# Lead-in of a two-layer decoder trunk: ten heads' weights laid anew in place of sixteen, the first head's loaded in the pair loop, and tile 0 put ahead in the last pair

## The chip, the core and the metric

The kernel runs on one core of one Trainium2 chip. The metric is the device time of one execution in microseconds (us). TensorE (PE) multiplies matrices into PSUM, VectorE (DVE), ScalarE (ACT) and GpSimd (POOL) work element by element, and SyncE (SP) issues most transfers; GpSimd issues the indirect gathers. All transfers of the core run on its 16 DMA engines.

## The reference

Two layers, each a mixer followed by a PEER channel mixer, over 512 tokens of 1024 floats:

```
h = x
layer 0: h = h + stick_breaking_attention(rmsnorm(h));  h = h + peer(rmsnorm(h))
layer 1: h = h + sliding_window_attention(rmsnorm(h));  h = h + peer(rmsnorm(h))

peer(x):   q  = x @ w_query                         # 8 heads, 2 halves of 128
           sc = q . sub_keys                        # 128 scores for each half
           16 best of each half -> 256 sums -> 16 best: numbers of 16 experts of 16384, softmax gate
           out = sum over heads and experts of gate * gelu(x . expert_u[e]) * expert_v[e]
```

For each token, head and layer, 16 rows of `expert_u` and 16 rows of `expert_v` are fetched, 4 KB each.

## The kernel before

The 512 tokens are four tiles of 128 (`TT = 4`), treated in two halves of two tiles (`NT = 2`): tiles 0 and 1, then 2 and 3. Each engine has its own instruction list, written out by hand, and engines meet at semaphores only.

**The lead-in.** Layer 0's attention for tiles 0 and 1 is a loop over 8 pairs of heads (`first_pair`, and `last_pair` for pair 7). In a pair, TensorE makes the scores (`z0`), ScalarE the two sigmoids (`gates0`), VectorE the running product and the attention weights (`stick0`), TensorE turns and applies them (`transpose0`, `apply0`) and multiplies with the output weights (`output`), and VectorE adds into `h` (`add_output`). The projections of pair i+1 are done within pair i. SP loads the weights of pair i+1 (`load_pair0`) once the same weights of pair i have been stored again in DRAM in long rows (`lay_pair0`, then `qkv_stored`); each pair it also stores keys and values (`store_kv`).

In the same loop SP lays the PEER query weights anew: `lay_peer` copies a head's 1 MB of `w_query` columns (rows of 1 KB) and its 128 KB of keys (rows of 512 B) from DRAM to DRAM, so that a later load takes 9 KB for each partition (`peer_laid`). Layer 0's eight heads are laid in the pairs, layer 1's eight behind them. In the last pair the engines also normalise and turn tiles 2 and 3 (`norm(1, 1, ...)`), for which the second half waits.

**The first unit.** After the last pair, tiles 0 and 1 are normalised for PEER (`norm_root_tiles(2)`, `norm_tiles(2, ...)`), turned, and job 0 (head 0) is done tile by tile: `query_tile`, `score_tile`, and on VectorE `choose_halves`, `choose_pairs`, `choose_experts`. Then the loop begins.

**The loop.** A unit is one head of one tile; 64 units in `ORDER` (heads 0 to 5 for the first half, 6 and 7 for both, 0 to 5 for the second, then the same for layer 1). A job is two units. Slot n computes the products of unit n on VectorE (`products`, with rows in `u_ring`), the weighted sum of unit n-1 on TensorE (`unit`, rows in `v_ring`), and chooses the experts of unit n+1. GpSimd issues 16 gathers for `u_ring` and 16 for `v_ring` in a slot; the rings have 8 places each. The weights of a job lie in one buffer, `peer_w`, so that `load_peer(job + 1)` waits until both halves of the queries of `job` are done (`pq_done`). In slot 0 TensorE first does the keys and half the queries of job 1 (`start_score`) and only then `rows(0)`, which releases `picked_rep` on VectorE and the first gather into `v_ring`.

Of the kernel before, what the change touches and what calls it, by code (L numbers as in the profile page):

```python
# [13 lines left out]
P = 128  # L14
D = 1024
# [33 lines left out]
ORDER = [(hd, 0) for hd in range(6)] + [(6, 0), (6, 1), (7, 0), (7, 1)] + [(hd, 1) for hd in range(6)]  # L49
SLOTS = 8  # L50
# [15 lines left out]
def first_tile(s):  # L66

    return NT * (s % 2)
# [45 lines left out]

def last_unit(layer, half):

    return layer * LAYER_UNITS + NT * max(j for j, (_, part) in enumerate(ORDER) if part == half) + NT - 1

# [11 lines left out]
def build(nc, x, sb_norm, sb_w_qkv, sb_w_o, sw_norm, sw_w_qkv, sw_q_gain, sw_k_gain, sw_sinks, sw_w_o,  # L130
# [6 lines left out]
    peer_laid = nc.dram_tensor("peer_laid", (JOBS // 2, P, D * 2 + 2 * P), F32, kind="Internal").ap()  # L137
    kv_kept = nc.dram_tensor("kv_kept", (PAIRS, P, 2, NS), F32, kind="Internal").ap()

    with ExitStack() as ctx:  # L140
# [14 lines left out]
        rstd = sb("rstd", [P, NT])  # L155

# [204 lines left out]
        def _(sp):  # L361
# [11 lines left out]
            def lay_peer(layer, hd):  # L373
                to, (w_from, keys_from) = peer_laid[PEER_HEADS * layer + hd], peer_source(layer, hd)
# [3 lines left out]
            def load_peer(job):  # L378
# [3 lines left out]
                if job < 2:  # L382
# [67 lines left out]
            for i in range(PAIRS):  # L450
# [11 lines left out]
            load_peer(0)  # L462
# [4 lines left out]
            for hd in range(PEER_HEADS):  # L467
                lay_peer(1, hd)
# [41 lines left out]
        def _(pool):  # L510
# [45 lines left out]

            for n in range(ALL_UNITS + 1):
# [18 lines left out]
        def _(act):  # L576
# [12 lines left out]
            def norm_root_tiles(m):  # L589

                for n in range(NT):
# [10 lines left out]
            def norm_copies(m, x_to, tiles=range(NT), banks=(z_own, t_own)):  # L602

                for n in tiles:
                    for b, bank in enumerate(banks):
                        act.wait_ge(xT_done, 2 * (NT * m + n) + b + 1)
                        act.activation(x_to[:, 4 * b:4 * b + 4, n * P:(n + 1) * P],  # L607
                                       bank[:].rearrange("p (k s) -> p k s", k=4), ACT.Copy).then_inc(xT_ready, 1)
# [154 lines left out]
            def last_pair(i):  # L763
# [3 lines left out]
                norm_copies(1, xT[1], [0], (qk_bank, vo_bank))  # L767
                copy_attnT0(0, i, 0)
                copy_attnT0(0, i, 1)
                gates0(0, i, 2)  # L770
                gates0(0, i, 3)
                norm_copies(1, xT[1], [1], (qk_bank, vo_bank))
# [851 lines left out]
```

## Time and profile before

| what | value |
|---|---|
| runs of the kernel before | median 3119.79 us of 3 (3114.43 to 3121.3) |
| profiled execution | 3116.83 us, span 3115.1 us |
| TensorE busy | 2459.0 us (79%) |
| VectorE busy | 2326.9 us (75%) |
| ScalarE busy | 632.5 us (20%) |
| GpSimd busy | 1964.8 us (63%) |
| DMA | 1205.44 MB, mean 387 GB/s |

The rows further below come from the page of this one execution and from queries of its trace. A timeline row has the start in us, the duration in us, the engine (SPq and the like for an engine's DMA queue), the line, the operation, what is written and read, the count, and in brackets the idle time ahead and what ended it. Instructions of one row overlap, so that a row of x32 lasts less than 32 durations.

### The profile page before, as it was taken

The numbers are of one execution on the slowest core, as the hardware profiler recorded it, in microseconds if no ns is written. First come the engines' busy times: TensorE is split into PE (matmuls) and PEld (weight loads), VectorE is DVE, ScalarE is ACT, GpSimd is POOL, SyncE is SP. The second block draws the span as 40 slices with busy tenths as digits, with TensorE's granted clock in tenths as the row PEclk, the third lists the DMA queues.
The fourth block names the chain that finished last, engine by engine and source line by source line (L and its number), as shares of the span: only waits on it lengthen the run. The fifth ranks groups of instructions, "written<-read, shape, count | busy, mean of one in ns | idle before, by whom it ended". The sixth has DMA issues, their size and how long they took to land.

```text
span 3115.1 us, 31035 instructions
## 1 busy us (share of the span) xinstructions
PE 2459.0 (79%) x9168; PEld 1050.8 (34%) x9168; DVE 2326.9 (75%) x5659; ACT 632.5 (20%) x2156; POOL 1964.8 (63%) x2114
## 2 busy tenths in 40 slices
PE   8937888897777788788777878888777777778777
PEld 6634354453122233233322323433322222222211
DVE  2348877788777778888877878878877777777774
ACT  2312221323011122212311222222211011110111
POOL 1126766567777766576676666665677766677775
PEclk9968999999999999899999989999899999999999
DMA  9889999999999999999999999999999999999999
GB/s 290 276 295 391 406 409 392 390 392 396 410 409 410 409 403 345 393 404 393 384 409 410 402 360 365 401 402 352 357 409 409 410 410 410 410 409 408 407 397 346
DMA packets 378421, 1205.44 MB, mean 387 GB/s; under 512 B 37008, under 2 KB 96912, under 8 KB 374928
## 3 DMA queue, kind: packets, MB, share of 16 engines
q0 software_dynamic: 294912, 1073.87, 87.6%
q1 hardware_dynamic: 83344, 129.59, 12.2%
q8 instruction: 77, 1.26, 0.2%
q14 instruction: 88, 0.72, 0.1%
HBM read 1186.54 MB, written 35.65 MB: 392 GB/s over the span
## 4 chain that ended last, share of the span: by engine, by line
DMA 27%; PE 26%; DVE 25%; POOL 11%; issue 9%; SPq 1%; ACT 1%; DVEq 0%; ACTq 0%; POOLq 0%
DMA u_ring<-in_peer_u,expert 18%; PE acc L1087 11%; DVE u_ring L1471 9%; DMA v_ring<-in_peer_v,row_expert 7%; POOL v_ring L552 6%; POOL u_ring L552 5%; PE qk_bank L877 4%; PE vo_bank L884 1%; DVE h L1324 1%; DVE h L1479 1%; PE vo_bank L1018 1%; PE z_bank L930 1%; SPq L376 1%; PE vo_bank L957 1%; DVE x_cur L1467 1%
## 5 line engine op out<-in xcount | busy, mean ns | idle before, releaser
L1087 PE MATMUL acc<-v_ring,weight 128*32 128x512 f32 x4096 | 1539.2, 638 | 363.1 <-DMA v_ring<-in_peer_v,row_expert 307.0
L1471 DVE CUSTOM_DVE_ANT_0 u_ring<-u_ring,x_cur 128x1024 f32<-128x1024 f32 x1024 | 1226.1, 1218 | 398.6 <-DMA u_ring<-in_peer_u,expert 383.8
L552 POOL DMA_INDIRECT v_ring<-in_peer_v,row_expert x1024 | 972.9, 950 | 618.4 <-PE acc L1087 347.5
L552 POOL DMA_INDIRECT u_ring<-in_peer_u,expert x1024 | 974.6, 952 | 381.5 <-issue 265.4
L1087 PEld LDWEIGHTS acc<-v_ring,weight 128*32 128x32 f32 x4096 | 332.9, 114 | 1354.5 <-DMA v_ring<-in_peer_v,row_expert 697.9
L877 PE MATMUL qk_bank<-xT,peer_w 128*128 128x256 f32 x992 | 229.0, 385 | 0.0
L739 ACT ACTIVATE weight<-row_mask,row_coef 128x32 f32<-128x32 f32 x1024 | 224.1, 307 | 2.2
L877 PEld LDWEIGHTS qk_bank<-xT,peer_w 128*128 128x128 f32 x992 | 185.4, 192 | 48.4 <-issue 25.1
L722 ACT ACTIVATE gelu_exp<-g 128x16 f32<-128x16 f32 x64 | 13.6, 213 | 922.1 <-DVE g L1488 922.1
L1479 DVE TENSOR_TENSOR h<-acc,h 128x512 f32<-128x512 f32 x128 | 82.0, 682 | 38.4 <-PE acc L1087 38.4
L548 POOL TENSOR_SCALAR_AFFINE_SELECT work<-work 128x128 f32<-128x128 f32 x32 | 13.6, 438 | 137.1 <-ACT work L634 136.8
L729 ACT ACTIVATE row_expert<-t_bank 128x16 uint32<-128x16 f32 x64 | 11.8, 184 | 381.7 <-PE t_bank L1074 381.7
L1007 PE MATMUL t_bank<-ident,work 128*128 128x128 f32 x112 | 24.6, 349 | 78.0 <-DVE work L1398 78.0
L1471 DVE DVE_READ_ACCUMULATOR2_ANT hid<- 128x1 f32 x1024 | 84.7, 83 | 0.0
L1324 DVE TENSOR_TENSOR h<-z_bank,h 128x512 f32<-128x512 f32 x24 | 16.6, 692 | 86.2 <-PE t_bank L898 86.2
L1467 DVE COPY x_cur<-xn 128x1024 f32<-128x1024 f32 x64 | 78.5, 1227 | 0.1
L884 PE MATMUL vo_bank<-w_v,xT 128*128 128x128 f32 x640 | 77.0, 277 | 0.0
L884 PEld LDWEIGHTS vo_bank<-w_v,xT 128*128 128x128 f32 x640 | 74.2, 192 | 5.0 <-issue 4.6
L1069 PE MATMUL t_bank<-octet_is,coef_rep 128*128 128x16 f32 x128 | 23.2, 257 | 58.7 <-DVE coef_rep L1503 58.7
L977 PEld LDWEIGHTS qk_bank<-w_queries,xT 128*128 128x128 f32 x512 | 58.4, 192 | 13.4 <-issue 13.4
L877 PE MATMUL qk_bank<-xT,w_queries 128*128 128x256 f32 x256 | 60.7, 391 | 1.0 <-ACT xT L607 0.7
L977 PE MATMUL qk_bank<-w_queries,xT 128*128 128x128 f32 x512 | 61.4, 278 | 0.0
(214 smaller groups left out, 2463.6 us busy)
## 6 DMA issues: line engine op xcount, KB each, us to landing
peer_w<-peer_laid SPq DMA_DIRECT2D x26, 1152.0 KB, 8.4
peer_laid<-in_peer_w_query SPq DMA_DIRECT2D x16, 1024.0 KB, 7.8
u_ring<-in_peer_u,expert POOLq DMA_INDIRECT x1024, 13.6
v_ring<-in_peer_v,row_expert POOLq DMA_INDIRECT x1024, 13.6
wo<-in_sb_w_o SPq DMA_DIRECT2D x16, 512.0 KB, 5.6
w_queries<-in_sw_w_qkv SPq DMA_DIRECT2D x4, 2048.0 KB, 32.4
wo<-in_sw_w_o SPq DMA_DIRECT2D x32, 256.0 KB
w_queries<-in_sb_w_qkv SPq DMA_DIRECT2D x8, 512.0 KB, 5.0
```

What stands on the lines that cost most here:

```text
L376: sp.dma_start(to[:, 2 * D:].rearrange("p (a c) -> p a c", a=2), keys_from).then_inc(peer_stored, 16)
L552: pool.indirect_dma_start(ring[:, slot, :], None, table.rearrange("l e d -> (l e) d"), bass.IndirectOffsetOnAxis(ap=rows, axis=0), element ...
L739: act.activation(weight[:, o, :], row_mask[:, o % GROUPS, :], ACT.Copy, scale=row_coef[:, o:o + 1]).then_inc(weight_ready, 1)
L877: ins = pe.matmul(dst, w[:, k, :], x_in[:, k, :], start=(k == 0), stop=(k == KC - 1))
L884: ins = pe.matmul(dst[:, n * P:(n + 1) * P], x_in[:, k, n * P:(n + 1) * P], w[:, k, :], start=(k == 0), stop=(k == KC - 1))
L930: scores0 = pe.matmul(z[:, 0:(t + 1) * P], qT_sets[b][rows, n * P:(n + 1) * P], kT_sets[b][rows, 0:(t + 1) * P], start=True, stop=(p == 0) ...
L977: ins = pe.matmul(qk_bank[:, n * P:(n + 1) * P].rearrange("p (a c) -> p a c", a=2), xT[p % 2][:, k, n * P:(n + 1) * P], heads[:, k, :, i - ...
L1087: ins = pe.matmul(acc[c][g * GROUP_ROWS:(g + 1) * GROUP_ROWS, :], weight[:, octet_of(k), :], v_ring[:, k % SLOTS, c * BANK:(c + 1) * BANK] ...
L1324: ins = dve.tensor_tensor(part, banks[c], part, ALU.add)
L1467: step(dve.tensor_copy(x_cur[:], xn[:, tile_of(n), :]))
L1471: dve.tensor_tensor_reduce(row, row, x_cur[:], 1.0, 0.0, ALU.mult, ALU.add, hid[:, n % 2, k:k + 1]).then_inc(u_slots_free, 1)
L1479: ins = dve.tensor_tensor(part, acc[c][:], part, ALU.add)
```

## The change

- **Laying.** A list `LAID` names ten heads: heads 2 to 5 of layer 0 and 0 to 5 of layer 1. One is laid in each pair, two behind the loop. The other heads (0, 1, 6 and 7 of layer 0, 6 and 7 of layer 1) are always loaded directly from the inputs, in two transfers; heads 0 and 1 of layer 0 twice.
- **The first load.** `load_peer(0)` and the gain row of the PEER norm are issued in pair 4 of the loop, in place of behind it.
- **The last pair.** Tile 0 goes ahead: its output, addition, norm, turning and queries. Tiles 2 and 3 are normalised after tile 0 and turned after its queries, tile 1 last.
- **GpSimd** waits, ahead of its first gather, until all kept keys and values are stored, as `u_ring` holds the sets of odd pairs.

SP's queue in pair 4, from the output weights on. Before:

```order
L418 DMA wo<-in_sb_w_o 128x1024 [waits wo_done]
L440 DMA kv_kept<-kv_mem 128x256 [waits proj_copied]
L441 DMA kv_kept<-kv_mem 128x256
L375 DMA peer_laid<-in_peer_w_query 128x8x256
L376 DMA peer_laid<-in_peer_sub_keys 128x2x128
L401 DMA qkv_laid<-w_queries 128x1024 [waits w_q_landed]
```

The same place of the change:

```order
L426 DMA wo<-in_sb_w_o 128x1024 [waits wo_done]
L448 DMA kv_kept<-kv_mem 128x256 [waits proj_copied]
L449 DMA kv_kept<-kv_mem 128x256
L392 DMA peer_w<-in_peer_w_query 128x8x256 [waits pq_done]
L393 DMA peer_w<-in_peer_sub_keys 128x2x128
L466 DMA gain_b<-in_ffn_norm 128x1024
L383 DMA peer_laid<-in_peer_w_query 128x8x256
L384 DMA peer_laid<-in_peer_sub_keys 128x2x128
L409 DMA qkv_laid<-w_queries 128x1024 [waits w_q_landed]
```

Three transfers now stand between the keys' store and the laying; the store of the pair's query weights comes after them.

SP's queue where job 1's weights are loaded, behind the pair loop. Before, with the last of the eight layings of layer 1 at the head:

```order
L375 DMA peer_laid<-in_peer_w_query 128x8x256
L376 DMA peer_laid<-in_peer_sub_keys 128x2x128
L384 DMA peer_w<-in_peer_w_query 128x8x256 [waits pq_done]
L385 DMA peer_w<-in_peer_sub_keys 128x2x128
L471 DMA gain_b<-in_sw_norm 128x1024 [waits xn_ready]
L389 DMA peer_w<-peer_laid 128x2304 [waits peer_stored,pq_done]
```

The same place of the change:

```order
L420 DMA kv_mem<-kv_kept 128x256 [waits o_done]
L421 DMA kv_mem<-kv_kept 128x256
L426 DMA wo<-in_sb_w_o 128x1024 [waits wo_done]
L392 DMA peer_w<-in_peer_w_query 128x8x256 [waits pq_done]
L393 DMA peer_w<-in_peer_sub_keys 128x2x128
L480 DMA gain_b<-in_sw_norm 128x1024 [waits xn_ready]
L397 DMA peer_w<-peer_laid 128x2304 [waits peer_stored,pq_done]
```

Job 1's weights follow the output weights directly; no laying stands between them.

VectorE in the last pair, from the last scan's product to the norm of tile 0 (`work` holds the attention weights; `qk_bank`, `vo_bank`, `x_cur` and `acc` the outputs). Before:

```order
L1341 TENSOR_TENSOR work<-work 128x256
L1324 TENSOR_TENSOR h<-qk_bank,h 128x512
L1324 TENSOR_TENSOR h<-vo_bank,h 128x512
L1324 TENSOR_TENSOR h<-x_cur,h 128x512
L1324 TENSOR_TENSOR h<-acc,h 128x512
L1308 ISA
L1311 RECIPROCAL rstd<-root 128x1
L1315 SCALAR_TENSOR_TENSOR xn<-h,rstd,gain_b 128x1024
```

The same place of the change, from tile 0's addition on:

```order
L1339 TENSOR_TENSOR h<-qk_bank,h 128x512
L1339 TENSOR_TENSOR h<-vo_bank,h 128x512
L1348 SCALAR_TENSOR_TENSOR work<-work,later 128x256
L1356 TENSOR_TENSOR work<-work 128x256
L1326 ISA
L1327 RECIPROCAL rstd<-root 128x1
L1330 SCALAR_TENSOR_TENSOR xn<-h,rstd,gain_b 128x1024
L1553 SCALAR_TENSOR_TENSOR xn<-h,rstd_last,gain_b 128x1024 x2
L1339 TENSOR_TENSOR h<-x_cur,h 128x512
L1339 TENSOR_TENSOR h<-acc,h 128x512
```

Tile 0's addition and norm stand ahead of tile 1's addition, and the two norms of tiles 2 and 3 (x2) between them; before, those two stood ahead of the pair's first scan.

The diff, cut to its core:

```diff
+LAID = [(0, hd) for hd in range(2, 6)] + [(1, hd) for hd in range(6)]
...
-            def lay_peer(layer, hd):
-                to, (w_from, keys_from) = peer_laid[PEER_HEADS * layer + hd], peer_source(layer, hd)
+            def lay_peer(k):
+                to, (w_from, keys_from) = peer_laid[k], peer_source(*LAID[k])
...
-                if job < 2:
+                if (layer, hd) not in LAID:
                     w_from, keys_from = peer_source(layer, hd)
                     sp.dma_start(w_pq, w_from).then_inc(wpq_landed, 16)
                     sp.dma_start(keys, keys_from).then_inc(wpq_landed, 16)
                 else:
                     if job == 2:
-                        sp.wait_ge(peer_stored, 32 * (JOBS // 2))
-                    sp.dma_start(peer_w[:], peer_laid[PEER_HEADS * layer + hd]).then_inc(wpq_landed, 16)
+                        sp.wait_ge(peer_stored, 32 * len(LAID))
+                    sp.dma_start(peer_w[:], peer_laid[LAID.index((layer, hd))]).then_inc(wpq_landed, 16)
...
                 store_kv(i, i % 2)
-                lay_peer(0, i)
+                if i == PAIRS // 2:
+                    load_peer(0)
+                    sp.dma_start(gain_b[:, 1, :], ffn_norm[0:1, :].broadcast_to([P, D])).then_inc(peer_gain_landed, 16)
+                lay_peer(i)
+            for k in range(PAIRS, len(LAID)):
+                lay_peer(k)
             sp.wait_ge(kv_stored, 32 * PAIRS + CREDIT)
-            sp.dma_start(gain_b[:, 1, :], ffn_norm[0:1, :].broadcast_to([P, D])).then_inc(peer_gain_landed, 16)
...
-            load_peer(0)
             sp.wait_ge(proj_done, PROJ * PAIRS + PROJ)
             load_pair_again(0)
             load_kept(1, 0)
             load_wo0(1, 0)
-            for hd in range(PEER_HEADS):
-                lay_peer(1, hd)
             load_peer(1)
...
+            pool.wait_ge(kv_stored, 32 * PAIRS + CREDIT)
             for n in range(ALL_UNITS + 1):
...
             def last_pair(i, b):
-                z0(0, i, 0, b)
-                z0(0, i, 1, b)
-                norm(1, 1, [0], (qk_bank, vo_bank))
+                for u in range(STEPS):
+                    z0(0, i, u, b)
                 pe.wait_ge(h_added, i * NT + CREDIT)
                 transpose0(0, i, 0)
                 transpose0(0, i, 1)
-                z0(0, i, 2, b)
-                z0(0, i, 3, b)
-                norm(1, 1, [1], (qk_bank, vo_bank))
                 apply0(0, i, [0, 1], b)
-                pe.wait_ge(xT_ready, 2 * NT * 2)
                 output(0, i, 0, out_banks(i)[0])
                 transpose0(0, i, 2)
                 transpose0(0, i, 3)
                 apply0(0, i, [2, 3], b)
+                turn(NT, 0)
+                pe.wait_ge(h_added, i * NT + 1 + CREDIT)
+                keys_T(0)
                 output(0, i, 1, out_banks(i)[1])
+                pe.wait_ge(xT_ready, 2 * (NT + 1))
+                query_tile(0, 0)
+                query_tile(1, 0).then_inc(first_pq_done, 1)
+                turn(NT + 1, NT)
+                pe.wait_ge(keysT_ready, 1)
+                pe.wait_ge(first_pqT_ready, 1)
+                score_tile(0).then_inc(first_score_done, 1)
+                turn(NT + 2, NT + 1)
+                turn(NT + 3, 1)
+                pe.wait_ge(xT_ready, 2 * 3 * NT)
+                query_tile(0, 1).then_inc(pq_done, 1)
+                query_tile(1, 1).then_inc(pq_done, 1)
...
+            last = PAIRS - 1
+            for u in range(STEPS - 1):
+                stick0(0, last, u)
+            add_output(0, last, 0, out_banks(last)[0])
+            stick0(0, last, STEPS - 1)
+            norm_tile(2, 0, 1, peer_gain_landed)
+            for n in range(NT):
+                dve.scalar_tensor_tensor(out=xn[:, NT + n, :], in0=h[:, NT + n, :], scalar=rstd_last[:, n:n + 1],
+                                         in1=gain_b[:, 0, :], op0=ALU.mult, op1=ALU.mult).then_inc(xn_ready, 1)
+            add_output(0, last, 1, out_banks(last)[1])
+            norm_tile(2, 1, 1, peer_gain_landed)
```

`turn(at, t)` turns tile `t` in eight transposes into two PSUM banks, which ScalarE copies (`copy_turned`). ScalarE's list for the last pair is in the same new order, with the table for the square root loaded inside the pair.

## Rows read from the trace of the kernel before

**Rows 1.** The page's DMA queues: packets, MB, share of 16 engines over the span.

```profile
q0 software_dynamic: 294912, 1073.87, 87.6%
q1 hardware_dynamic: 83344, 129.59, 12.2%
```

**Rows 2.** Stretches of two slots: busy us, granted clock, DMA share, GB/s.

```profile
898.60:940.30 41.70, 30.86 (x73) 7.29 (x72) 32.62 (x84) 4.61 (x22) 29.11 (x32) 0.92 1.03 409
940.30:984.20 43.90, 35.16 (x110) 13.22 (x109) 31.96 (x79) 5.25 (x22) 33.22 (x36) 1.00 1.02 410
```

**Rows 3.** Timeline from the first experts to the eighth product.

```profile
185.33 0.17 DVE L1455 SCALAR_TENSOR_TENSOR expert<-picked 128x16 uint32<-128x16 f32 x1
...
185.79 1.09 POOL L552 DMA_INDIRECT u_ring<-in_peer_u,expert  x1 [30.25 <-DVE expert L1455]
...
195.77 9.11 SPq L384 DMA_DIRECT2D peer_w<-in_peer_w_query  x1
196.28 1.22 DVE L1471 CUSTOM_DVE_ANT_0 u_ring<-u_ring,x_cur 128x1024 f32<-128x1024 f32 x1 [9.29 <-DMA u_ring<-in_peer_u,expert]
...
214.93 0.17 DVE L1455 SCALAR_TENSOR_TENSOR expert<-picked 128x16 uint32<-128x16 f32 x1
...
222.35 0.66 PE L1027 MATMUL vo_bank<-ident,peer_w 128*128 128x128 f32 x2 [40.67 <-DMA peer_w<-in_peer_sub_keys]
...
229.31 1.21 DVE L1471 CUSTOM_DVE_ANT_0 u_ring<-u_ring,x_cur 128x1024 f32<-128x1024 f32 x1
```

**Rows 4.** A stretch ahead of the eighth product, columns as in rows 2.

```profile
216.00:232.00 16.00, 9.65 (x37) 8.27 (x38) 3.03 (x6) 0.46 (x2) 0.94 (x1) 0.65 0.20 72
```

**Rows 5.** The tile u_ring from 140 to 300 us: its gathers' landing times.

```profile
DMA to landing us min/median/max: 3.8/8.9/13.2
```

**Rows 6.** Direct loads issued from 151 to 155 and 195 to 206: us to landing.

```profile
peer_w<-in_peer_w_query SPq DMA_DIRECT2D x1, 1024.0 KB, 7.7
...
peer_w<-in_peer_w_query SPq DMA_DIRECT2D x1, 1024.0 KB, 21.7
```

**Rows 7.** SP's queue from 163 to 185, 157 to 160, 940 to 984.

```profile
q1 hardware_dynamic: 7247, 7.56, 104.9%
...
q1 hardware_dynamic: 1055, 0.83, 86.6%
...
q1 hardware_dynamic: 144, 1.18, 6.5%
```

**Rows 8.** Timeline of SP: the query weights of pair 6.

```profile
105.99 0.38 SPq L396 DMA_DIRECT2D w_queries<-in_sb_w_qkv  x1
```

**Rows 9.** DMA issues from 20 to 140 us: the loads of query weights.

```profile
w_queries<-in_sb_w_qkv SPq DMA_DIRECT2D x6, 512.0 KB, 5.0
```

**Rows 10.** The chain of work from 100 to 116 us: the query projection of pair 6.

```profile
112.03 3.65 PE qk_bank L877 x16
```

**Rows 11.** Timeline of the last pair and of job 0.

```profile
148.17 2.48 DVE L1304 SCALAR_TENSOR_TENSOR xn<-h,rstd,gain_b 128x1024 f32<-128x1024 f32 x2
...
150.56 0.42 DVE L1333 TENSOR_TENSOR_SCAN work<-work,later 128x128 f32<-128x128 f32 x1
...
153.73 1.11 PE L870 MATMUL qk_bank<-ident,xn 128*128 128x128 f32 x4
...
158.60 0.69 DVE L1324 TENSOR_TENSOR h<-qk_bank,h 128x512 f32<-128x512 f32 x1 [1.62 <-PE vo_bank L898]
...
163.93 1.06 ACT L596 ACTIVATE xn<-h 128x1024 f32<-128x1024 f32 x1 [0.52 <-DVE h L1324]
...
165.34 0.79 PE L870 MATMUL z_bank<-ident,xn 128*128 128x128 f32 x4 [0.95 <-DVE xn L1315]
...
165.64 1.28 DVE L1315 SCALAR_TENSOR_TENSOR xn<-h,rstd,gain_b 128x1024 f32<-128x1024 f32 x1
...
167.67 6.15 PE L1061 MATMUL qk_bank<-xT,peer_w 128*128 128x128 f32 x32 [0.69 <-ACT xT L607]
...
176.60 3.84 PE L1061 MATMUL qk_bank<-xT,peer_w 128*128 128x128 f32 x32 [1.45 <-ACT xT L607]
```

More of the change, by code:

```diff
@@ L112, in loads_to, with pieces_to @@
     return sum(new_weights(j) for j in range(job + 1))
+def pieces_to(job):
+    return sum(new_weights(j) * (1 if job_of(j)[:2] in LAID else 2) for j in range(job + 1))
 def last_unit(layer, half):
@@ L587, in norm_roots, with norm_root_tiles @@
                 act.activation(root[:], sumsq[:], ACT.Sqrt, bias=eps[:], scale=1.0 / D).then_inc(root_ready, NT)
-            def norm_root_tiles(m):
-                for n in range(NT):
+            def norm_root_tiles(m, tiles=range(NT)):
+                for n in tiles:
                     if m == 0:
@@ L600, in norm_root_tiles, with copy_turned, norm_copies @@
                                    scale=1.0 / D).then_inc(root_ready, 1)
[L602 to L608, printed above, removed]
+            def copy_turned(at, x_to, n):
+                for b, bank in enumerate((z_own, t_own)):
+                    act.wait_ge(xT_done, 2 * at + b + 1)
+                    act.activation(x_to[:, 4 * b:4 * b + 4, n * P:(n + 1) * P],
+                                   bank[:].rearrange("p (k s) -> p k s", k=4), ACT.Copy).then_inc(xT_ready, 1)
+            def norm_copies(m, x_to):
+                for n in range(NT):
+                    copy_turned(NT * m + n, x_to, n)
             def copy_qk0(p, i, b=0):
@@ L1305, in norm, with norm_tile @@
                                              in1=gain_b[:, which, :], op0=ALU.mult, op1=ALU.mult).then_inc(xn_ready, 1)
-            def norm_tiles(m, which, landed):
+            def norm_tile(m, n, which, landed):
+                dve.wait_ge(root_ready, NT * m + n + 1)
                 dve.sem_clear(dve_step)
-                for n in range(NT):
-                    dve.wait_ge(root_ready, NT * m + n + 1)
-                    dve.reciprocal(rstd[:, n:n + 1], root[:, n:n + 1]).then_inc(dve_step, 1)
-                    dve.wait_ge(dve_step, n + 1)
-                    if n == 0:
-                        dve.wait_ge(landed, 16)
-                    dve.scalar_tensor_tensor(out=xn[:, n, :], in0=h[:, n, :], scalar=rstd[:, n:n + 1],
-                                             in1=gain_b[:, which, :], op0=ALU.mult, op1=ALU.mult).then_inc(xn_ready, 1)
+                dve.reciprocal(rstd[:, n:n + 1], root[:, n:n + 1]).then_inc(dve_step, 1)
+                dve.wait_ge(dve_step, 1)
+                dve.wait_ge(landed, 16)
+                dve.scalar_tensor_tensor(out=xn[:, n, :], in0=h[:, n, :], scalar=rstd[:, n:n + 1],
+                                         in1=gain_b[:, which, :], op0=ALU.mult, op1=ALU.mult).then_inc(xn_ready, 1)
             def add_output(p, i, n, banks):
```

80 lines of the change are left out of this document (37 added, 43 removed).

## Prediction

> **What bounds the kernel now.** I read the page's list of DMA queues first, because the loop is built on gathers: their queue (q0) fills 87.6% of sixteen engines' span and the SP queue (q1) 12.2%, together all of it [rows 1]. The stretch view confirms it slot by slot: a slot of the expert loop with nothing but its 32 gathers takes 41.7 us, a slot that also loads one head's laid weights 43.9 us, both with the DMA engines at their highest share and 409 to 410 GB/s [rows 2]. No arithmetic engine is full in either. So a microsecond by which the loop starts sooner should come back as a microsecond at the end, and a microsecond of extra transfer inside the loop should be lost.
>
> Then I read the lead-in as a timeline [rows 3]. The first expert numbers are ready at 185.33 + 0.17 = 185.5. The first product starts at 196.28, the second unit's expert numbers are there at 215.1, and then VectorE stands until 229.31: its next instruction waits for TensorE, which itself waits 40.67 us for the weights of job 1. SP issued that load only at 195.77, behind the eight layings of layer 1. The stretch from 216 to 232 shows what the wait costs: the DMA engines are 20% busy [rows 4]. This hole is the place of the change. The eighth product (229.31) is my marker: from there on before and after do the same work in the same order, so the time is the marker's shift plus what the loop itself loses.
>
> **The change part by part.**
>
> *Marker minus first experts.* Before it is 229.31 - 185.5 = 43.8 us. After, job 1's load is issued when job 0's queries are done and no laying stands ahead of it. What is late next is VectorE's own row: 0.3 us to the first gather, the gather's landing, and from the first product to the end of the second unit's expert choice 214.93 + 0.6 - 196.28 = 19.2 us [rows 3]. The landing lies between 3.8 us, the fastest of the early gathers [rows 5], and the 10.5 us from the first issue to 196.28, which it took amid the layings. I take 5, near the lower end, since the layings are gone. Sum 24.5 us, so 19.3 us are saved; with 10.5 us of landing it would be 13.8, with 3.8 and without the small waits of the first products about 21.5.
>
> That holds only if job 1's weights are no later than VectorE. From their landing to the marker TensorE and VectorE need 229.31 - 222.35 = 7.0 us [rows 3], so they must land within 17.5 us of the first experts. The same direct load, issued on a short queue for job 0, landed in 7.7 us; job 1's, behind layings and beside gathers, took 21.7 us for its larger part [rows 6]. After the change I put its issue about 2.5 us before the first experts (the second query tile ends 5.1 us before them now, and two more turned tiles are put ahead of it). Landing then comes 5 to 19 us after the first experts: inside the limit except at the far end.
>
> *The pair loop.* Head 0's weights and a 0.5 MB gain row are now queued in pair 4, ahead of that pair's laying. Their price comes from the q1 rows of three stretches [rows 7]: nearly pure laying is 104.9% of 22 us for 7.56 MB, or 3.6 us for a head's 1.18 MB; direct loading is 86.6% of 3 us for 0.83 MB, or 3.7 us; the laid load is 6.5% of 44 us for 1.18 MB, or 2.9 us. The gain adds 0.5 MB at about 410 GB/s, 1.3 us. So 5.0 us are put ahead of the store of pair 5's query weights, and SP issues the next query load only when that store is done. That is at 105.99 now [rows 8]; the load lands in 5.0 us [rows 9], at 111.0, and TensorE starts on it at 112.03 without having waited [rows 10]. Cover is 1.0 us, so TensorE stands 5.0 - 1.0 = 4.0 us. Later pairs are counted from the stalled one and have the queue as before. Bounds: 0, if the gaps in the queue take it up, and 5.
>
> *The last pair.* Before, VectorE normalises tiles 2 and 3 from 148.17 and comes to the pair's first scan only at 150.56: 2.4 us. TensorE turns the second of them from 153.73, with 1.9 us between the scores and the application. Both go behind tile 0 now. Tile 0's additions end at 158.60 + 1.28 = 159.88, so at 155.6 after. From there squaring, root and normalising take 3.0 us (163.93 to 166.92 for tile 1) and turning and copying 2.3 (165.34 to 167.67), so tile 0's queries could start at 160.9; the second output, 2.0 us, is still ahead of them on TensorE, which makes it about 162 in place of 167.67 [rows 11]. Against that 5.7 us, a turned tile and its copies now stand between the queries and the scores, some 1.2 us. That leaves 4.5. The query tile itself took 6.15 us at first and 3.84 for the second tile [rows 11]; of that difference I count 0.5 us as gained, since it can fall either way: 5.0 in all. Bounds 2 (only the first wait goes) and 7.5.
>
> *Inside the loop.* Six loads (heads 6 and 7 of both layers, heads 0 and 1 of layer 0 again) are direct in place of laid: 3.7 - 2.9 = 0.8 us of DMA each, 4.8 in all, in slots where the engines are full. Bounds 0 and 5. The Trainium skill ("DMA: Bandwidth & Descriptors", Specifications) puts line rate at pieces of 512 B and more; a direct load's larger part comes in 1 KB pieces, so by the page it would cost what a laid one does and this term would be 0. The rows differ by 0.8 us, and I take the rows.
>
> *At nothing.* GpSimd's new wait for the kept keys and values is over some 30 us before the first experts, as their stores are queued ahead of the last layings. Six fewer layings are 6 x 3.6 = 22 us of DMA, but they are the hole's cause and are not counted twice. The two layings behind the pairs run beside the last pair, and nobody waits for what follows them in the queue until slot 1; with that cover gone they would cost 7.2 us.
>
> *Sum*, against the profiled execution's own 3116.83 us (span 3115.1 and 1.7 around it; 3 us under the median of the runs shown, 3119.79): + 4.0 - 5.0 - 19.3 + 4.8 = -15.5, so 3101 us.
>
> **The rivals.**
> *The loads are free.* Pair 4's queue takes the added load up in its gaps and direct loads cost no more in the loop. For it: landing times spread more than the 0.8 us at issue. Against: the q1 rows, and the 1.0 us of cover. 3101 - 8.8 = 3092. This is also where the page's line rate would lead.
> *Job 1's weights stay the bound.* Issued 2.5 us before the first experts and landing 26.6 us later, as now (195.77 to 222.35), they put the marker 31 us behind the first experts: 12.7 us saved, not 19.3, 3108 us. For it: 1 KB pieces beside gathers. Against: the 26.6 us had layings ahead of them. The Trainium skill (same page, Queues, rings and completion order) has each DMA engine go round robin between the queues with work, by packets; that speaks for this rival once gathers are under way, and the 21.7 us landing beside gathers agrees.
> *No change that can be told.* That, with the stall at 5, the last pair at 2 and the loop at 5: + 5 - 2 - 12.7 + 5 = -4.7, 3112 us. Within 0.2% is 6 us, about what a measurement of this kernel can tell from no change.
> *Slower.* The six direct loads are late for their queries. A direct load needed 14 us more beside gathers than on a short queue [rows 6]. If TensorE waited that long at each of six jobs, 84 us would be lost: 3181. It decides from 15.5 + 6 = 21.5 us on, 3.6 per load. Against: two slots, 84 us or more, lie between one head's load and its use.
>
> **How the numbers follow.** Forecast 0.58, loads free 0.18, weights late 0.12, no change 0.08, slower 0.04. The first three are faster by over 0.2%: 0.88; within 0.2% 0.08; slower 0.04. The forecast's own range is 3095 to 3107. The outer range runs from all terms at their good ends (0 - 7.5 - 21.5 + 0, 3088) to the no-change case (3112).
>
> **What would show it.** In the changed profile: the wait for job 1's weights (40.67 us now) under 10 us; the eighth product near 209; the first experts near 184.5; a stall of 4 us on the query weights of pair 6; slots with a direct load 0.8 us longer than with a laid one. Wrong would be: VectorE still standing over 5 us ahead of the eighth product, or slots in the loop growing by more than a microsecond where the loads did not change.

## The result and the profile after

The changed kernel takes 3097.44 us (median of 4 runs, 3090.89 to 3099.67) against 3120.55 us for the kernel before on the same chip: a ratio of 0.9926, 95% interval 0.9912 to 0.9939. That is 23 us faster, where the prediction had 3101 us and a sum of -15.5 us. Timed a second time beside other kernels (3098.61 us, median of 6) the ratio was 0.9934, interval 0.9921 to 0.9947. Of these ten runs eight lie between 3097.3 and 3099.7 us and two at 3090.2 and 3090.9. The first profiled execution (span 3088.8 us) is one of those two, so each step is read in a second profile too, of an execution of 3099.03 us (span 3097.0).

The page's queue rows of the changed kernel, columns as in [rows 1]:

```profile
q0 software_dynamic: 294912, 1073.87, 88.4%
q1 hardware_dynamic: 82480, 122.51, 11.7%
```

The gathers are what they were; SP's queue moves 7.1 MB less, the six layings. The timeline of the changed kernel, from pair 4 to the eighth product and on to slot 5 (start, us, engine, line, operation, tiles, count, and what ended an idle time ahead of it):

```profile
95.55 0.50 SPq L392 DMA_DIRECT2D peer_w<-in_peer_w_query  x1
...
108.65 0.38 SPq L404 DMA_DIRECT2D w_queries<-in_sb_w_qkv  x1
...
111.44 0.37 PE L950 MATMUL z_bank<-u_ring 64*128 64x128 f32 x1
...
113.73 3.72 PE L897 MATMUL qk_bank<-xT,w_queries 128*128 128x256 f32 x16 [1.80 <-DMA w_queries<-in_sb_w_qkv]
...
148.43 0.37 PE L950 MATMUL z_bank<-u_ring 64*128 64x128 f32 x1
...
165.00 3.73 PE L1081 MATMUL qk_bank<-xT,peer_w 128*128 128x128 f32 x32
...
177.04 0.38 SPq L392 DMA_DIRECT2D peer_w<-in_peer_w_query  x1
...
180.03 0.18 DVE L1470 SCALAR_TENSOR_TENSOR expert<-picked 128x16 uint32<-128x16 f32 x1
...
181.12 1.09 POOL L561 DMA_INDIRECT u_ring<-in_peer_u,expert  x1 [26.95 <-issue]
...
183.23 0.66 PE L1047 MATMUL vo_bank<-ident,peer_w 128*128 128x128 f32 x2 [4.98 <-DMA peer_w<-in_peer_sub_keys]
...
186.27 1.22 DVE L1486 CUSTOM_DVE_ANT_0 u_ring<-u_ring,x_cur 128x1024 f32<-128x1024 f32 x1 [4.60 <-DMA u_ring<-in_peer_u,expert]
...
204.99 1.21 DVE L1486 CUSTOM_DVE_ANT_0 u_ring<-u_ring,x_cur 128x1024 f32<-128x1024 f32 x1
...
401.09 1.21 DVE L1482 COPY x_cur<-xn 128x1024 f32<-128x1024 f32 x1
```

Against [rows 3]: job 1's weights are issued at 177.04, 3.2 us ahead of the first experts (180.21) where they were issued 10.3 us behind them, and they are there 6.2 us later, not 26.6. The 40.67 us wait is 4.98. The eighth product, at 204.99, has no wait ahead of it: it follows the first product at VectorE's own pace, 18.7 us.

To cut both traces at the same places one needs three more rows of the kernel before: the first scores of pair 6 and of pair 7 on TensorE, and the copy that opens slot 5.

```profile
111.53 0.37 PE L930 MATMUL z_bank<-u_ring 64*128 64x128 f32 x1
...
146.66 0.37 PE L930 MATMUL z_bank<-u_ring 64*128 64x128 f32 x1
...
429.40 1.23 DVE L1467 COPY x_cur<-xn 128x1024 f32<-128x1024 f32 x1
```

And the second trace of the changed kernel:

```profile
111.41 0.38 SPq L404 DMA_DIRECT2D w_queries<-in_sb_w_qkv  x1
...
114.23 0.37 PE L950 MATMUL z_bank<-u_ring 64*128 64x128 f32 x1
...
116.80 5.36 PE L897 MATMUL qk_bank<-xT,w_queries 128*128 128x256 f32 x16 [2.07 <-DMA w_queries<-in_sb_w_qkv]
...
153.13 0.37 PE L950 MATMUL z_bank<-u_ring 64*128 64x128 f32 x1
...
184.78 0.18 DVE L1470 SCALAR_TENSOR_TENSOR expert<-picked 128x16 uint32<-128x16 f32 x1
...
209.90 1.21 DVE L1486 CUSTOM_DVE_ANT_0 u_ring<-u_ring,x_cur 128x1024 f32<-128x1024 f32 x1
...
406.58 1.23 DVE L1482 COPY x_cur<-xn 128x1024 f32<-128x1024 f32 x1
```

Each stretch is the difference of two of these starts (the experts count from the end of their row), and each entry is the stretch after minus the stretch before, in us:

| stretch | before | forecast | first trace | second trace |
|---|---|---|---|---|
| start to pair 6's scores | 111.5 | 0 | -0.1 | +2.7 |
| pair 6's scores to pair 7's (the stall) | 35.1 | +4.0 | +1.9 | +3.8 |
| pair 7's scores to the first experts | 38.8 | -5.0 | -7.1 | -7.0 |
| first experts to the eighth product | 43.8 | -19.3 | -19.0 | -18.9 |
| eighth product to slot 5 | 200.1 | 0 | -4.0 | -3.4 |
| slot 5 to the span's end | 2685.7 | +4.8 | +2.0 | +4.7 |
| sum | 3115.1 | -15.5 | -26.3 | -18.1 |

The first line is no effect of the change: load0_last_pair and load0_again below are one kernel and reach pair 6's scores at 111.7 and 113.4.

### The profile page after: what moved, and what is told of

Its sections match the earlier page's. It is cut to its first block, busy times and chain, and to the rows that moved or that the text cites. A ratio compares the mean times of both kernels' runs of the same rounds, so it can differ in the third digit from the quotient of the medians.

```text
span 3088.8 us, 31035 instructions
## 1 busy us (share of the span) xinstructions
PE 2448.1 (79%) x9168; PEld 1046.9 (34%) x9168; DVE 2326.1 (75%) x5659; ACT 632.9 (20%) x2156; POOL 1968.6 (64%) x2114
## 4 chain that ended last, share of the span: by engine, by line
PE 27%; DMA 27%; DVE 24%; POOL 10%; issue 9%; ACT 1%; SPq 0%; DVEq 0%; ACTq 0%; POOLq 0%
DMA u_ring<-in_peer_u,expert 19%; PE acc L1107 11%; DVE u_ring L1486 9%; DMA v_ring<-in_peer_v,row_expert 8%; POOL v_ring L561 5%; PE qk_bank L897 5%; POOL u_ring L561 5%; PE vo_bank L904 2%; DVE h L1494 1%; DVE h L1339 1%; PE vo_bank L1038 1%; DVE x_cur L1482 1%; PE z_bank L950 1%; PE t_bank L1027 1%; DVE top L1400 1%
## 5 line engine op out<-in xcount | busy, mean ns | idle before, releaser
L737 ACT ACTIVATE gelu_exp<-g 128x16 f32<-128x16 f32 x64 | 13.6, 213 | 941.6 <-DVE g L1503 941.6
L1027 PE MATMUL t_bank<-ident,work 128*128 128x128 f32 x112 | 23.9, 341 | 77.3 <-DVE work L1413 77.3
L1339 DVE TENSOR_TENSOR h<-z_bank,h 128x512 f32<-128x512 f32 x24 | 16.6, 691 | 79.5 <-PE t_bank L918 79.5
```

Source lines behind the costliest of these rows:

```text
L1027: ins = pe.transpose(t_own[:, n * WIN + b * P:n * WIN + (b + 1) * P], prob[:, a, n, b * P:(b + 1) * P], ident[:])
L1339: ins = dve.tensor_tensor(part, banks[c], part, ALU.add)
```

## The experiments

My theory, the queue theory: the gain comes from the layings that no longer stand ahead of job 1's weights on SP's queue. Two rivals: the bytes theory (the DMA engines bound the kernel, so it is the 22 us of laying not done that is won, wherever it stood), and the last-pair theory (the new order and head 0's early weights bring the first experts sooner, and that is most of it). Times are medians; "before" is the kernel before in the same runs.

**Ten laid heads, and nothing else.** The table, the choice between laid and direct, and the old place of the last two layings:

```diff
+LAID = [(0, hd) for hd in range(2, 6)] + [(1, hd) for hd in range(6)]
...
-            for hd in range(PEER_HEADS):
-                lay_peer(1, hd)
+            for k in range(PAIRS, len(LAID)):
+                lay_peer(k)
             load_peer(1)
```

> The kernel before with ten laid heads and six direct ones, and nothing else: head 0 is loaded behind the pairs and the last pair keeps its order, so two layings (7.2 us) still stand ahead of job 1's weights. Queue theory (the gain is the layings that no longer stand ahead of job 1's weights): job 1's weights land some 22 us sooner than in the kernel before, the eighth product is about 17 us nearer to the first experts, first experts near 185.5, time 15 to 19 us under the kernel before (3102 to 3105). Last-pair theory (most of the changed kernel's gain is the new order of the last pair and head 0's early weights, which bring the first experts sooner): this kernel lacks both, so under 10 us, 3111 or more.

3099.70 us against 3118.87: 0.9938, interval 0.9925 to 0.9952, 19.2 us faster. The part alone carries most of the gain, and the last-pair theory falls. Its timeline:

```profile
182.91 0.39 SPq L390 DMA_DIRECT2D peer_w<-in_peer_w_query  x1
...
187.77 0.17 DVE L1461 SCALAR_TENSOR_TENSOR expert<-picked 128x16 uint32<-128x16 f32 x1
...
211.81 1.21 DVE L1477 CUSTOM_DVE_ANT_0 u_ring<-u_ring,x_cur 128x1024 f32<-128x1024 f32 x1
```

The eighth product is 23.9 us behind the experts (187.94), as near as in the changed kernel.

**The old last pair in the changed kernel.** TensorE's, VectorE's and ScalarE's parts are those of the kernel before; ten laid heads, head 0's weights in pair 4 and GpSimd's wait stay:

```diff
+                if i == PAIRS // 2:
+                    load_peer(0)
+                    sp.dma_start(gain_b[:, 1, :], ffn_norm[0:1, :].broadcast_to([P, D])).then_inc(peer_gain_landed, 16)
+                lay_peer(i)
...
+            pool.wait_ge(kv_stored, 32 * PAIRS + CREDIT)
```

> The changed kernel with the last pair in the order of the kernel before; ten laid heads, and head 0's weights in pair 4, stay. By the two traces, tile 0's first experts come 7 us later than in the changed kernel: 7 us over it, 3104. By the forecast's own term, 5 us: 3102. If the first experts' lead is taken back in the loop, 0 to 2 us: 3098. Last-pair theory: 13 us or more, 3110.

3106.03 us against 3118.87 (0.9961, interval 0.9948 to 0.9975): 7.4 to 8.6 us over the changed kernel's two medians, nearer to the 7 us of the two traces than to the forecast's 5. It is also 6.3 us over ten_laid_alone, from which it differs by the move of head 0's weights and the gain row, by the place of the last two layings and by GpSimd's wait: without the new order, the move alone is a loss. Its timeline, of the slowest of its five executions (3109.60 us), shows where:

```profile
112.87 0.38 SPq L402 DMA_DIRECT2D w_queries<-in_sb_w_qkv  x1
...
117.18 5.41 PE L885 MATMUL qk_bank<-xT,w_queries 128*128 128x256 f32 x16 [2.75 <-DMA w_queries<-in_sb_w_qkv]
```

The stretch from pair 6's scores to pair 7's is 4.5 us longer than before. Another 2.5 us come in the last pair, from pair 7's scores to the first experts (41.3 us, before 38.8): tile 0's output products, which took 1.1 and 1.0 us before, took 2.05 and 1.91 here, and the granted clock of 163.72:168.80 is 0.50, the lower level of 1.2 GHz. So the 7.4 to 8.6 us hold a slower clock too.

**Head 0's weights in the last pair.** One line of the changed kernel:

```diff
-                if i == PAIRS // 2:
+                if i == PAIRS - 1:
```

> The changed kernel with head 0's weights and the gain row queued in pair 7 in place of pair 4, where no query weights stand behind them. Stall theory, by the traces: the query weights of pair 6 are back at their old place and TensorE loses 1.8 us less, so 1 to 2 us under the changed kernel, 3096; by the forecast's term of 4.0 us, 3093. Rival: the weights now land after 163, when the keys are turned, or the gain row after 159.9, when tile 0 is normalised, and the first experts come as much later as that takes: up to 6 us over the changed kernel.

3093.62 us against 3118.87 (0.9920, interval 0.9906 to 0.9933), and in a second set of runs:

> The kernel load0_last_pair as it is, beside the other two: 3092 to 3095, and no wait for the query weights of pair 6 in its second trace either. If its gain over the changed kernel was chance, it is 3096 to 3099 and shows such a wait.

3095.14 us against 3122.16 (0.9917, interval 0.9904 to 0.9931). This is the fastest kernel of the study, 2 to 5 us under the changed one by medians, though the intervals of the ratios overlap, so that the gain in time is not settled. That the stall is gone is: the query weights of pair 6 come without a wait, in both its profiles. The second one's rows:

```profile
108.03 0.38 SPq L404 DMA_DIRECT2D w_queries<-in_sb_w_qkv  x1
...
113.42 0.37 PE L950 MATMUL z_bank<-u_ring 64*128 64x128 f32 x1
...
113.85 3.72 PE L897 MATMUL qk_bank<-xT,w_queries 128*128 128x256 f32 x16
...
148.54 0.37 PE L950 MATMUL z_bank<-u_ring 64*128 64x128 f32 x1
```

From pair 6's scores to pair 7's it takes 35.1 us, as before. In the kernels with the load in pair 4 and layings behind it the same stretch took 37.0, 38.9 (the changed kernel), 39.6 (old_last_pair), 40.1 (all_loads_direct) and 37.9 (six_more_laid): the stall is 1.9 to 5.0 us, 3.6 in the mean. The rival (weights or gain too late for tile 0) did not come: the first experts are 32.1 and 32.0 us behind pair 7's scores here, 31.8 in the changed kernel.

**All loads direct.** The ten layings stay, and nobody reads them:

```diff
-                if (layer, hd) not in LAID:
-                    w_from, keys_from = peer_source(layer, hd)
...
-                    sp.dma_start(peer_w[:], peer_laid[LAID.index((layer, hd))]).then_inc(wpq_landed, 16)
+                w_from, keys_from = peer_source(layer, hd)
+                sp.dma_start(w_pq, w_from).then_inc(wpq_landed, 16)
+                sp.dma_start(keys, keys_from).then_inc(wpq_landed, 16)
```

> The changed kernel with all 28 loads of head weights direct from the given arrays, the ten layings kept though nobody reads them: 20 more direct loads in the loop, the lead-in up to job 2 untouched. By the forecast's price (0.8 us of DMA each, and the engines are full): 16 us over the changed kernel, 3113. By the traces' 0.6 us of DMA each: 12 us, 3109. If direct loads cost the loop nothing, as the slots with the six direct loads suggest: 0 to 3 us, 3098 to 3100.

3107.14 us against 3118.87 (0.9971, interval 0.9959 to 0.9983), 8.5 to 9.7 us over the changed kernel. So direct loads are not free; the 20 cost some 0.45 us each in the whole, in which the longer stall of this kernel is counted too. The best place to read the price is slots 48 to 58, where six loads are laid in one kernel and direct in the other, and the slots between them differ by 0.2 us at most. Slots 48 and 50 as stretches of the changed kernel (columns as in [rows 2]; two stretches of its lead-in, used further down, stand first), then of all_loads_direct:

```profile
164.00:168.00 4.00, 4.00 (x30) 3.37 (x29) 1.29 (x2) 1.52 (x4) 0.00 (x0) 1.00 0.52 199
...
232.00:264.00 32.00, 27.42 (x149) 14.27 (x148) 25.16 (x49) 10.76 (x22) 20.36 (x21) 1.00 1.01 397
...
2377.11:2421.79 44.68, 35.98 (x112) 13.43 (x111) 32.16 (x81) 5.46 (x23) 33.66 (x36) 1.00 1.03 410
2463.70:2509.56 45.86, 36.00 (x114) 13.71 (x113) 32.03 (x81) 5.73 (x24) 31.83 (x35) 0.96 1.03 411
```

```profile
2387.96:2433.30 45.34, 35.34 (x111) 13.41 (x110) 32.16 (x81) 5.46 (x23) 33.81 (x36) 1.00 1.03 404
2475.00:2521.75 46.75, 34.54 (x114) 13.62 (x113) 32.16 (x80) 5.73 (x24) 32.41 (x35) 1.00 1.03 405
```

They are 0.66 and 0.89 us longer, and the six slots 0.63 to 0.89, mean 0.75. The DMA share is the same 1.03 and the rate falls from 410 or 411 to 404 or 405 GB/s: the engines are as busy and move less. The Trainium skill ("DMA: Bandwidth & Descriptors", Specifications) puts line rate at pieces of 512 B and more, by which this price would be 0; the larger part of a direct load comes in 1 KB pieces, and the slots do not agree with the rule.

**Nothing laid.** The kernel above without its layings, and without the wait for them:

```diff
-                lay_peer(i)
-            for k in range(PAIRS, len(LAID)):
-                lay_peer(k)
```

> The kernel all_loads_direct without its ten layings, 36 us of DMA work less in the lead-in. Queue theory: eight of the ten lie in idle time of the DMA engines beside the pairs, the last two beside the last pair; what is won is only that no laying stands ahead of the query weights behind pair 4, 2 to 5 us under all_loads_direct (3107): 3102 to 3105. Bytes theory: 36 us under it, 3071.

3105.48 us against 3118.99 (0.9957, interval 0.9945 to 0.9970), 1.7 us under all_loads_direct, within the spread of both. The bytes theory, which wanted 36 us, falls in this form: eight of the ten layings stand beside the pairs, in idle time of the DMA engines. The stall is gone here too (pair 6's scores to pair 7's: 35.1 us), although head 0's weights are in pair 4: the load and the laying behind it make it together.

**Job 1's weights ahead of the layings.** One line of the kernel before is moved:

```diff
+            load_peer(1)
             for hd in range(PEER_HEADS):
                 lay_peer(1, hd)
-            load_peer(1)
```

> The kernel before with one line moved: job 1's weights are queued ahead of layer 1's eight layings, which follow it; the number of layings and of bytes is that of the kernel before. Queue theory (what stands ahead of job 1's weights made the hole): they land within 17.5 us of the first experts, VectorE no longer waits in front of the eighth product, and since the layings then share the DMA engines with gathers, what is won is the idle time of the DMA engines in the hole, 80% of 16 us: 13 us under the kernel before, 3106. Bytes theory (the gain is that 22 us of laying are no longer done): nothing is won, 3119.

3114.66 us against 3118.99 (0.9992, interval 0.9983 to 1.0): 4.3 us by the medians and 2.5 by the ratio, whose interval reaches 1, so that a gain is not clear of none. My theory's 13 us missed by 9 or more, and the bytes theory's nothing was nearer. The wait for job 1's weights is 4.96 us and the eighth product 27.0 us behind the experts, as expected; but of the 16.7 us by which slot 1 starts sooner than before, 5.0 are left at slot 3. Its stretches:

```profile
160.00:186.00 26.00, 16.34 (x100) 13.77 (x96) 13.22 (x43) 10.10 (x21) 0.07 (x1) 0.82 0.45 153
...
212.00:240.00 28.00, 11.76 (x42) 8.19 (x43) 25.06 (x66) 3.97 (x19) 19.37 (x21) 0.59 1.05 408
```

and the kernel before, with one stretch of its first query tile and one behind its eighth product:

```profile
160.00:186.00 26.00, 16.24 (x98) 13.58 (x94) 13.35 (x42) 10.21 (x21) 0.20 (x1) 0.87 1.06 351
168.00:174.00 6.00, 6.00 (x36) 6.00 (x36) 0.00 (x0) 0.14 (x1) 0.00 (x0) 0.62 1.09 358
212.00:240.00 28.00, 11.26 (x46) 9.31 (x46) 13.89 (x31) 1.94 (x6) 7.91 (x10) 0.68 0.53 198
257.00:289.00 32.00, 26.75 (x130) 13.44 (x128) 25.33 (x50) 10.49 (x21) 17.61 (x19) 0.84 0.97 376
```

The idle time of the DMA engines has moved, from 212:240 (0.53) to 160:186 (0.45), 13 and 14 us of it. I had not counted that before the move the layings ran ahead of the first gather, in time that is now empty. So the order alone gains little while sixteen heads are laid: the work that job 1's load no longer waits for is still owed, and the loop pays it. The queue theory needs this half of the bytes theory: the eighth product is a measure of the gain only where the layings are not put behind it.

**Six more laid in the changed kernel,** to rows that nobody reads:

```diff
             load_wo0(1, 0)
+            for k in range(len(LAID), JOBS // 2):
+                lay_peer(k)
             load_peer(1)
```

> The changed kernel with the six other heads laid too, ahead of job 1's weights, to rows that nobody reads; loads, last pair and loop stay. Queue theory: job 1's weights, which landed 6 us after their issue at 177.0 in the changed kernel, wait for 6 x 3.6 = 22 us of laying and land near 205, where VectorE needs them by 198: 7 us, and up to 14 if the first gathers slow the layings; 3104 to 3111. Bytes theory: the 22 us of DMA work come back whole, 3119. If the layings are hidden: 3097.

3120.44 us against 3118.99 (1.0005, interval 0.9996 to 1.0014): the whole gain is given back, 21.8 us over changed_again, with the new last pair and all else in place.

```profile
186.04 1.09 POOL L564 DMA_INDIRECT u_ring<-in_peer_u,expert  x1 [28.39 <-issue]
...
195.79 11.14 SPq L393 DMA_DIRECT2D peer_w<-in_peer_w_query  x1
...
220.68 0.66 PE L1050 MATMUL vo_bank<-ident,peer_w 128*128 128x128 f32 x2 [37.50 <-DMA peer_w<-in_peer_sub_keys]
...
226.29 0.42 DVE L1477 TENSOR_TENSOR picked_rep<-picked,in_octet 128x256 f32<-128x256 f32 x1 [12.97 <-PE t_bank L1097]
```

I had expected 7 to 14 us, by a load as quick as in the changed kernel and 22 us later. It is issued only 14 us later than in changed_again (181.79), but 9.8 us behind the first gather, and takes 24.9 us to arrive, not 6.2.

The time is also the one that the bytes theory had named, 3119. This run alone doesn't part the two, as the six layings both stand ahead of the load and are 22 us of work. What parts them are the layings that cost nothing: the eight beside the pairs (nothing_laid) and the two behind them (eight_laid, below). As far as these runs show, a laying is paid for where no idle time of the DMA engines is left ahead of the gathers.

**Three more laid, and two fewer,** in load0_last_pair:

```diff
-LAID = [(0, hd) for hd in range(2, 6)] + [(1, hd) for hd in range(6)]
+LAID = [(0, hd) for hd in range(2, 8)] + [(1, hd) for hd in range(7)]
```

> The kernel load0_last_pair with three more laid heads, five layings behind the pairs: the three fill DMA time that stands empty between 164 and 177, and three loads in the loop become laid. If that time is free: first experts and the eighth product unchanged, 3 x 0.7 = 2 us less in the loop, 3091.5. Rival: the three layings push job 1's weights past the first gathers, as six did in six_more_laid; then up to 11 us come back, 3104.

3108.69 us against 3122.16 (0.9957, interval 0.9944 to 0.9971), 13.6 us over load0_again. The rival came, with half the layings of six_more_laid and a little more than the 11 us it was given:

```profile
182.19 1.09 POOL L561 DMA_INDIRECT u_ring<-in_peer_u,expert  x1 [27.38 <-issue]
...
182.69 0.66 SPq L392 DMA_DIRECT2D peer_w<-in_peer_w_query  x1
...
210.14 0.66 PE L1047 MATMUL vo_bank<-ident,peer_w 128*128 128x128 f32 x2 [30.82 <-DMA peer_w<-in_peer_sub_keys]
...
215.88 0.42 DVE L1474 TENSOR_TENSOR picked_rep<-picked,in_octet 128x256 f32<-128x256 f32 x1 [7.29 <-PE t_bank L1094]
```

The load is issued 5.3 us later than in load0_again (177.39), which puts it 0.5 us behind the first gather and no longer 4.1 ahead of it; it takes 27.5 us in place of 6.4. It isn't the gathers alone that hold it. The output weights, issued at 181.95 and next ahead of it on SP's queue, took 12.9 us to land, and in the 2 us from 198 on the two queues moved (packets, MB, share):

```profile
wo<-in_sb_w_o SPq DMA_DIRECT2D x1, 512.0 KB, 12.9
...
q0 software_dynamic: 167, 0.61, 78.9%
q1 hardware_dynamic: 167, 0.17, 24.5%
```

The load first waits, some 12 us, for what its own queue still holds, and then gets as many packets as the gathers, in pieces of a quarter of their size: at 0.17 MB in 2 us its 1.18 MB would take 14 us (an estimate from this row). The other way:

```diff
-LAID = [(0, hd) for hd in range(2, 6)] + [(1, hd) for hd in range(6)]
+LAID = [(0, hd) for hd in range(2, 6)] + [(1, hd) for hd in range(4)]
```

> The kernel load0_last_pair with eight laid heads, all beside the pairs: the two layings behind the pairs are gone and two more loads of the loop are direct, both in slots 44 to 63. If the two layings behind the pairs cost nothing and a direct load costs 0.7 us (slots 44 to 63 grew by 3.7 to 4.5 us with six direct loads): first experts unchanged, slots 44 to 63 1.4 us longer, 3095 against 3093.6. Rival: the two layings (7.2 us of DMA work beside the last pair) hold something up there; then the first experts come 2 us or more sooner and the time falls under 3092.

3097.27 us against 3122.16 (0.9928, interval 0.9915 to 0.9942), 2.1 us over load0_again in the same runs, where 1.4 was expected; the first experts are 31.9 us behind pair 7's scores, 32.0 in load0_again. The two layings behind the pairs cost nothing up there.

**The changed kernel again,** unchanged, in the runs of the three before these two:

> The changed kernel as it is, for a second trace and for times on the same chip as the other three. If the stall on the query weights of pair 6 varies from run to run, its trace shows one between the 1.8 us of its first trace and the 4.9 us (3.26 of wait, 1.63 in a slower projection) of all_loads_direct, which has the same lead-in; the time is 3094 to 3100, and a longer stall goes with the longer time. If the stall is fixed, it is 1.8 us again.

3098.61 us against 3118.99 (0.9934, interval 0.9921 to 0.9947). The stall varies: the second trace, shown above, has 3.8 us, and it belongs to the longer time.

## Why the prediction was right, and where its terms were off

**What bounds the kernel** held: the eighth product is 24.3 us sooner in the first trace and the span 26.3 shorter, and slots with more DMA time became longer. It held because the layings were dropped: in job1_ahead, where they follow the load, the eighth product is 16.7 us sooner than before, and the time 4.3 us shorter at best.

**First experts to the eighth product** is the term that decided, and it was right: 24.5 us forecast, 24.8 and 24.9 measured, made as the prediction made it (a landing of 5.15 and 4.74 us where I took 5, then VectorE's 18.7 and 19.3 where I took 19.2). Its condition held with room: job 1's weights were there 3.0 us behind the first experts, limit 17.5. That this is the cause is shown by adding the layings back (six_more_laid: the term returns to 41.5 us, and the time with it) and by doing this part alone (ten_laid_alone). The limit of 17.5 us was a guard on the wrong thing, though, as the load's own time is not fixed. It went with the place of the issue:

| kernel | issue against first gather | issue to TensorE's use |
|---|---|---|
| ten_laid_alone | 5.3 us ahead | 6.7 us |
| changed, first and second trace | 4.1 ahead | 6.2, 6.2 |
| thirteen_laid | 0.5 behind | 27.5 |
| six_more_laid | 9.8 behind | 24.9 |
| before [rows 3] | 10.0 behind | 26.6 |

Two things differ between the upper and the lower rows, and not the gathers alone: in the lower ones SP's queue was not empty either. Before, the last laying, issued at 188.88, landed 20.1 us later, 13 us behind the issue of the load; in six_more_laid it was 17 us; in thirteen_laid the output weights were 12 us behind it. How long a direct load takes beside gathers with nothing ahead of it on its queue is shown by job 2's load in all_loads_direct, issued at 196.24, 12 us behind the first gather:

```profile
peer_w<-in_peer_w_query SPq DMA_DIRECT2D x1, 1024.0 KB, 12.4
```

In nothing_laid it is 11.9, in the loop of all_loads_direct from 300 us on 16.5 (median of 24). So the gathers make 6 us into 12 or more, and the rest of the 25 to 27 us is what still stood on SP's queue. The rival "job 1's weights stay the bound" was both together. How near the changed kernel is to it, no run shows, as none issues job 1's load behind the first gather on an empty queue; by 12.8 to 19.4 us until the keys, too, are there (job 2's load and the loop's median), it would come 14 to 21 us behind the first experts, about the limit (an estimate). The Trainium skill ("DMA: Bandwidth & Descriptors", Queues, rings and completion order) lets each DMA engine go round robin between the queues with work; the 167 packets of either queue in thirteen_laid agree with that.

**The pair loop.** Forecast 4.0 us, bounds 0 and 5; measured 1.9 and 3.8, and 1.9 to 5.0 over five traces. The place and the cause are right: the query weights of pair 6 are issued 20.3 and 21.3 us behind those of pair 5, not 17.3. The make-up is not: the wait is 1.7 to 3.3 us (in six_more_laid with a second one of 1.4 at pair 7), and in three of the five traces the projection behind it takes 5.4 us in place of 3.7. In the second trace the granted clock is 1.00 ahead of the wait and 0.69 in this stretch, so a part of it ran at the lower level of 1.2 GHz:

```profile
117.00:122.00 5.00, 5.00 (x17) 4.09 (x18) 0.09 (x1) 0.00 (x0) 0.00 (x0) 0.69 1.01 292
```

**The last pair.** Mis-sized: forecast -5.0 us, measured -7.1 and -7.0. The start of tile 0's queries gained 4.4 us where 5.7 was forecast (21.0 us behind pair 7's scores before, 16.6 after), the way from the queries' end to the experts 0.2 us where a loss of 1.2 was. The rest is the step that failed: of the query tile's 6.15 us [rows 11] I counted 0.5 as gained, "since it can fall either way". It did not fall either way: it took 3.73 us in every trace with the new order, and 6.15, 6.56, 6.66 and 6.71 in the four with the old (before, ten_laid_alone, job1_ahead, old_last_pair). So 2.4 us. The granted clock of the stretch is 0.62 before (168:174), after TensorE had been busy 2.4 of the 4 us of 164:168, and 1.00 after (164:168, shown with the slots above); there TensorE comes to the queries from 4.85 us of work in 160:165, in which the granted clock is 0.68. The low stretch has moved ahead of the queries, onto the turning of a tile and the second output.

**Inside the loop.** The price was about right: 4.8 us forecast for six direct loads at 0.8; 0.75 in the cleanest slots of all_loads_direct, and 0.56 to 0.82 in slots 12 and 18 of the six traces with ten laid heads, which have one of the six each. The sum is less sure. From slot 5 to the end it is +2.0 and +4.7 us (changed kernel), +3.0 (ten_laid_alone), +5.8 (old_last_pair), +5.9 and +5.8 (load0_last_pair, load0_again), 4.5 in the mean, but job1_ahead, with the loop of the kernel before, reads +1.3, and of the changed kernel's +2.0 the six slots with a direct load (8, 12, 16, 18, 40, 44) make 0.05. The sign of being wrong, slots over a microsecond longer with the same load, did show in slots 6, 9 and 35 of the first trace (1.3 to 1.5 us); it shows in slots 6, 10 and 27 of job1_ahead too (1.1 to 2.7), so that a single trace can't tell it from scatter.

What was missing is a term of -3.5 us in the mean of these traces (-2.8 to -4.0) between the eighth product and slot 5. I had taken the eighth product as the end of the hole. It isn't: in the kernel before the DMA engines run at 0.97 and 376 GB/s in 257:289, behind it; the same place of the changed kernel, 25 us earlier (232:264, shown with the slots above), has 1.01 and 397. That is 21 GB/s over 32 us, or 1.7 us of transfer (an estimate from these two rows); the rest of the 3.5 us is not traced.

**At nothing.** The two layings behind the pairs are free (eight_laid). GpSimd's wait is not: the first gather is issued 0.91 us behind the experts in every trace with that wait, and 0.29 in the three without it (before, ten_laid_alone, job1_ahead). Nothing in the profile ends the idle time there ("issue"); the 0.6 us go with the wait, though no run changes the wait alone. They stand ahead of the landing, where the sum had 0.3 us.

**The sum.** The largest term was right. -15.5 came out as -26.3 and -18.1 because the last pair gave 2 us more, the stretch behind the eighth product 3.4 to 4.0 us that had no term, and, in the first trace, the stall and the loop took 2.1 and 2.8 us less; in the second the 2.7 us by which executions differ ahead of pair 6 work the other way. That 3101 is within 4 us of the median is luck in part: the sum was taken from an execution of 3116.83 us, 3.7 under the median of the kernel before, and against that median the change is -23 us.

Not settled: why the 14 direct loads of all_loads_direct outside slots 48 to 58 cost less than 0.75 us each (9 us in all, of which those six make 4.5).

## What to carry to other kernels

A load in small pieces that shares the DMA engines with a stream of gathers took twice as long behind the first of them as ahead of it, and four times as long where its own queue still held transfers too; so find what stands ahead of it on its queue and move that, and issue it ahead of the first gather. Moving work out of a queue gains only if the work is dropped or put into idle DMA time: work that is merely put behind is paid in the loop. A wait ends, as a cost, where the bound engine is full again, not where the waiting instruction starts.

## What was not expected of the hardware

A projection of 16 matmuls took 3.72 us in two traces, at a granted clock of 1.00, and 5.35 to 5.41 in three others, at 0.68 to 0.69; ahead of it TensorE had stood 1.65 and 1.80 us in the former, 2.07, 2.75 and 3.26 in the latter. A direct load of 1.18 MB took 6.0 to 6.7 us until its use when it was issued ahead of the gathers, 12.8 us to land beside them with nothing ahead of it on its queue, and 24.9 to 27.5 with transfers still ahead of it: a step of 21 us for 4.6 us of issue time from load0_again to thirteen_laid. Beside gathers the two queues moved 167 packets each in 2 us, but 0.61 and 0.17 MB. And with one more wait in GpSimd's program, on stores that were long done, the first gather was issued 0.6 us later.
